# Loads of 4 MB in place of 2 MB for the last three experts ahead of the loops in a one-core hybrid decoder step

## The edit

`PAIRED_FROM`, the number of the first load that may come as a pair, goes from 52 to 34. So loads 34 to 51 (the last three turns that are written out ahead of the loops) come as nine transfers of 4 MB instead of eighteen of 2 MB. What is loaded, where to, and in which order stays.

```diff
-PAIRED_FROM = UPS + PEEL * LOADS
+PAIRED_FROM = UPS + 5 * LOADS
```

## The computation

```python
def moe_ffn(h, router_w, router_b, w_up, b_up, w_down, b_down):
    logits = (x2d @ router_w + router_b).astype(jnp.float32)
    top_val, top_idx = lax.top_k(logits, TOP_K)
    gate = jax.nn.softmax(top_val, axis=-1)
    ...
    def expert_block(args):
        xblk, e = args
        u = xblk @ w_up[e] + b_up[e]
        glu, lin = jnp.split(u, 2, axis=-1)
        glu = jnp.minimum(glu, SWIGLU_LIMIT)
        lin = jnp.clip(lin, -SWIGLU_LIMIT, SWIGLU_LIMIT)
        act = glu * jax.nn.sigmoid(SWIGLU_ALPHA * glu) * (lin + 1.0)
        return act @ w_down[e] + b_down[e]
    ...
```

## Baseline

| what | value |
|---|---|
| time, median of 3 runs | 1131.33 us (1131.11 to 1132.11) |
| the profiled execution: time | 1132.19 us |
| the profiled execution: span | 1130.5 us |
| TensorE (PE) busy | 1085.2 us, 96% of the span |
| VectorE (DVE), ScalarE (ACT), GpSimd (POOL) busy | 39%, 16%, 2% |
| granted TensorE clock, mean | 0.984 |
| bytes moved | 460.43 MB, mean 407 GB/s |
| up loads into the ring | 41 of 4 MB, 42 of 2 MB |
| down loads into the ring | 21 of 4 MB, 16 of 2 MB |

### Profiler output for the unedited kernel

How to read it: one execution, slowest core, us unless ns; L and a number is a source line. 1 busy time by engine, 2 the same in 40 slices (tenths; PEclk the granted TensorE clock), 3 DMA queues, 4 the chain that set the end, 5 groups by cost and what they waited for, 6 DMA issues and landing times.

```text
span 1130.5 us, 14995 instructions
## 1 busy us (share of the span) xinstructions
PE 1085.2 (96%) x6120; PEld 486.9 (43%) x6120; DVE 444.3 (39%) x969; ACT 182.4 (16%) x376; POOL 24.7 (2%) x57
## 2 busy tenths in 40 slices
PE   7999999999999999999999998999998999999996
PEld 5777688633333333333333332333333333333334
DVE  3167563443333333444323234333333333333334
ACT  1163122211111111111101011111111111111112
POOL 1101100000000000000000000000000000000002
PEclk9999999999999999999999997999999999999999
DMA  9988988999999999999999999999999999999994
GB/s 373 418 338 338 333 296 343 412 392 410 425 427 395 430 427 437 430 429 432 433 428 432 435 430 430 432 431 430 430 432 431 431 431 431 434 429 427 428 424 200
DMA packets 34682, 460.43 MB, mean 407 GB/s; under 512 B 5216, under 2 KB 6240, under 8 KB 13248
## 3 DMA queue, kind: packets, MB, share of 16 engines
q1 hardware_dynamic: 28960, 448.33, 94.1%
q0 software_dynamic: 2688, 9.47, 2.3%
q10 hardware_dynamic: 2976, 1.81, 0.5%
HBM read 454.94 MB, written 4.65 MB: 407 GB/s over the span
## 4 chain that ended last, share of the span: by engine, by line
PE 73%; DMA 24%; DVE 2%; ACT 1%; issue 0%; DVEq 0%; SPq 0%; ACTq 0%
PE bank L1514 29%; DMA ring<-in_w_up 19%; PE bank L1575 15%; PE bank L1125 8%; PE bank L1557 4%; PE bank L1483 3%; PE bank L1381 3%; PE bank L1534 2%; DMA ring<-in_w_down 2%; DMA ring<-in_w_ada 2%; PE bank L1086 1%; PE bank L1492 1%; PE bank L1545 1%; PE bank L1727 1%; PE bank L1259 0%
## 5 line engine op out<-in xcount | busy, mean ns | idle before, releaser
L1514 PE MATMUL bank<-ring,arena 128*64 128x512 f32 x2000 | 451.3, 604 | 20.2 <-DMA ring<-in_w_up 19.9
L1514 PEld LDWEIGHTS bank<-ring,arena 128*64 128x64 f32 x2000 | 141.3, 139 | 319.1 <-issue 269.5
L1575 PE MATMUL bank<-ring,arena 128*64 128x512 f32 x944 | 211.9, 602 | 0.4 <-DMA ring<-in_w_down 0.4
L1575 PEld LDWEIGHTS bank<-ring,arena 128*64 128x64 f32 x944 | 66.2, 138 | 124.8 <-issue 124.1
L1125 PE MATMUL bank<-arena,ring 128*128 128x264 f32 x448 | 105.9, 391 | 0.7 <-DVE arena L1842 0.7
L2237 DVE COPY arena<-bank 128x512 f32<-128x512 f32 x32 | 22.1, 692 | 201.8 <-PE bank L1514 201.8
L2293 DVE TENSOR_TENSOR arena<-bank,arena 128x512 f32<-128x512 f32 x31 | 21.4, 692 | 183.0 <-PE bank L1575 183.0
L934 ACT ACTIVATE arena<-bank 128x512 f32<-128x512 f32 x32 | 19.1, 597 | 450.5 <-PE bank L1514 450.5
L1125 PEld LDWEIGHTS bank<-arena,ring 128*128 128x128 f32 x448 | 83.0, 190 | 18.3 <-issue 4.9
L2288 DVE TENSOR_TENSOR arena<-arena,bank 128x512 f32<-128x512 f32 x120 | 74.2, 680 | 0.0
L2246 DVE TENSOR_TENSOR arena<-bank,bupT 128x512 f32<-128x512 f32 x64 | 44.0, 687 | 69.4 <-PE bank L1534 69.4
(11 more groups left out here) (344 smaller groups left out, 715.5 us busy)
## 6 DMA issues: line engine op xcount, KB each, us to landing
ring<-in_w_up SPq DMA_DIRECT2D x41, 4096.0 KB, 29.6
ring<-in_w_up SPq DMA_DIRECT2D x42, 2048.0 KB, 14.0
ring<-in_w_down SPq DMA_DIRECT2D x21, 4096.0 KB, 27.3
ring<-in_w_down SPq DMA_DIRECT2D x16, 2048.0 KB, 14.6
ring<-in_w_ada SPq DMA_DIRECT2D x24, 1024.0 KB, 11.3
ring<-in_w_in SPq DMA_DIRECT2D x12, 1024.0 KB, 11.4
arena<-in_w_up SPq DMA_DIRECT2D x9, 512.0 KB, 13.4
arena<-in_w_down SPq DMA_DIRECT2D x9, 512.0 KB, 8.5
```

The source lines that it names most:

```text
L1514: last = mm(bank[64 * half:64 * half + 64, b, :], xe[:, par, k % 4, k // 4, :], src[:, 512 * half:512 * half + 512], start=(k == 0), stop= ...
L1575: last = mm(bank[64 * half:64 * half + 64, b, :], acts[:, k, :], src[:, 512 * half:512 * half + 512], start=(k == 0), stop=(k == KT - 1))
```

## Timing with the edit

New time over old: 1.0027, so close to no change.

The changed kernel takes 1134.76 us (median of 10 runs, 1134.27 to 1135.49) against 1131.43 us before (10 runs, 1131.09 to 1132.53): +3.3 us. The ratio is 1.0027, with a 95% interval of 1.0019 to 1.0035. The profiled execution took 1134.93 us, its span is 1133.1 us. Forecast was 1134.9. The two profiled executions differ by 2.7 us only (1134.93 against 1132.19), since that of before lies 0.8 us above its median.

The account below looks back on a forecast made before the run. The prediction took the DMA stream of loads, not PE's work, as the bound from about 360 us on. Its terms, 4.9 - 0.7 - 0.6 = +3.6 us, gave 1134.9 us against the median, range 1133.0 to 1136.4.

Parts of the forecast that it names:

- (a): Pair 36/37 waits until 354.3 for its second buffer while the DMA queue runs empty: +4.9 us.
- (c): Queued 4 MB pairs cost 0.08 us less than two 2 MB loads; eight pairs: 0.6 us back, 1.3 at most.
- The bound: From about 360 us on, one DMA queue ends last: 29.2 us per expert against 26.5 on PE.
- (b): At load 38, the thin queue over 360 to 370 goes away: 0.7 us back, ends 0 and 1.7.
- the queue covers it: For most pairs, queued loads cover the one PE step by which the second half's buffer is free later.
- Absorbed: Rival: idle DMA at turn 16's bias work, about 700 us, takes up the delay; 1132 to 1133 us, chance 0.06.
- Fewer transfers save their fixed cost: Rival: nine fewer loads save up to 23 us of fixed cost; time could fall to 1112 us, chance 0.04.
- The empty queue costs more with 4 MB: Rival: pair 36/37 starts up 2.6 us slower on the empty queue; +6.2 us, 1137.5 us, chance 0.08.

Follow-up runs that it names:

- the run with the wait alone: Kernel before, with load 36 held until load 37's buffer is also free, all loads still 2 MB: 1135.96 us, ratio 1.0038.
- the pair alone: Kernel before, with only loads 36 and 37 additionally joined into one 4 MB load: 1135.66 us, ratio 1.0035.

## Review

### Why the prediction was right

The forecast was +3.6 us, measured +3.3. The measurement's interval is 2.1 to 4.0 us, and (a) and (c) both came out some tenths smaller than taken, with opposite signs in the sum, so that the agreement to 0.3 us is in part luck. By its steps:

- *The bound.* Right. A delay of the stream at 354 reached the end whole: +4.4 us in the run with the wait alone, for 4.9 us of data moved behind the wait less the pause that fell away. The rates after 400 are those of before, and PE's waits end 3.1 us later from 549 on.
- *(a) the stall, +4.9.* The mechanism is shown by the run with the wait alone. The landing of the pair was mis-sized: 13.8 us from issue to landing, where 12.4 had been taken from load 37's 7.5 plus 4.9. The next pair followed 9.5 us behind and stood at +4.5, so most of that excess did stay for a while. Two loads of 2 MB on the same empty queue landed as late (367.9): the second came 6.2 us behind the first, where 4.9 had been taken, and why is not shown. By the rate the hole costs 4.3 us (3.5 + 0.8), less than the 4.9 taken. At the end those two loads, in the run with the wait alone, gave +4.4. The fixed 2.0 us plus bytes of the Trainium skill ("DMA: Bandwidth & Descriptors", "Anatomy of one DMA — SWDGE (gpsimd) path") would have made it 11.6 us to the landing, by an estimate from it; the run shows 13.8, so the page's fit is further off here than load 37's row.
- *(b) the pause at 38, -0.7.* Right: 38/39 followed 36/37 without a pause, and 360 to 370 regained 0.6 us by the rate.
- *(c) cheaper bytes, -0.6.* The sign fits, the size is not resolved. From 38/39 to 50/51 the delay by landing fell from 4.5 to 3.4 us over six pairs, but 0.4 of this is a single step in the kernel before (load 44 landed 5.3 us behind load 43, where the others stand 4.9 apart), which leaves 0.1 a pair; the same step is in the 0.17 that the forecast took as its upper price. By the rate the loss is 3.7 us by 370 and 3.6 over 340 to 400, so what the pairs give back is some tenths. The run with the wait alone and the changed kernel differ by 1.0 us at the medians (0.6 by the rate), and their intervals overlap.
- *Not seen.* The prediction said of most pairs that "the queue covers it". That was true of this change by 36/37's own doing, and false of 42/43 and 38/39 as soon as the stall was taken away (+1.1 where -0.5 was expected, and +1.6; for 38/39 the expectation of that run saw the hole coming). For 42/43 the queue of the changed kernel was the wrong one to look at; the schedule of the variant itself was needed.
- *The rivals.* Absorbed: no, at the medians, by the run with the wait alone and by the chain (3.1 us late at 549 and 3.2 at 1097). Fewer transfers save their fixed cost: no; pair 36/37 on an empty queue pays it, and queued pairs are 9.7 us apart as before. The empty queue costs more with 4 MB: no; the pair landed 1.4 us later than forecast, but two loads of 2 MB landed as late, and the pair alone cost 4.1 at the end and the two halves apart 4.4.

### What to carry to other kernels

Where one DMA queue ends last, merging two loads is not free: the merged load waits for the later of two buffers, and it costs whatever the queue lacks to cover that wait. Compare, for each merged load, its new issue time with the landing of the load ahead, in the schedule as it will be after the change. Here a lead of 2.7 us was too short (42/43 in the run with pairs from 40), and leads of 6.2 and 6.4 us were enough (44/45 in that run, 38/39 in the changed kernel); where between the limit lies was not tried. Where the lead is short, keep the halves apart. The hole itself points at what the consumer does between two releases, and moving 2 us of unrelated work out of that stretch was worth more (-2.0 us) than all pairs could be (about 1 us, by the estimate below).

### What the runs showed that was not expected

- Larger transfers saved nearly nothing in a full queue: 4.9 us for 2 MB and 9.7 for 4 MB. By the difference between the run with the wait alone and the changed kernel (1.0 us at the medians, 0.6 by the rate), the nine pairs without their stalls would be worth about 1 us of 1131 at most; this is an estimate.
- A pair that goes out 2.7 us before the one ahead has landed is already late: 42/43 in the run with pairs from 40 landed 1.2 us late. The landing tells of the slowest engine only, and the rate (357 GB/s) shows that others had run dry.
- A stall gives cover to the loads behind it: 42/43 as a pair was in time in the changed kernel, with the stall at 36/37 ahead of it, and late without.
- Two profiled executions lost 1.0 and 1.9 us of transfer between 690 and 740, one with the stream early and one with it late. Why is open.
